# Hawk and sliding-window decoder step on 8 cores: gate products spread over the four 64x64 tiles of the array

**Trace summary.** How to read it: one execution, slowest core, us unless ns; L and a number is a source line. 1 busy time by engine, 2 the same in 40 slices (tenths; PEclk the granted TensorE clock), 3 DMA queues, 4 the chain that set the end, 5 groups by cost and what they waited for, 6 DMA issues and landing times.

```text
span 726.5 us, 9997 instructions; the slowest of 8 cores (721.5 to 726.5 us)
## 1 busy us (share of the span) xinstructions
PE 633.4 (87%) x3790; PEld 547.5 (75%) x3790; DVE 517.7 (71%) x753; ACT 385.9 (53%) x629; POOL 392.1 (54%) x272
## 2 busy tenths in 40 slices
PE   6896997998888889949499999999989969899894
PEld 6764775776666667738488888999989958788793
DVE  5977758877786886997978788630384885899303
ACT  5478585566648647754215444533454434566530
POOL 2636235526525533557424348888869652355593
PEclk9898999999999999989799999999999979999997
DMA  8900200200020022202154414343645431222211
GB/s 228 290 3 0 96 0 1 95 1 1 9 81 1 0 88 87 88 30 87 45 216 145 176 58 174 116 153 115 208 169 187 168 125 61 67 90 91 73 59 59
DMA packets 21263, 68.00 MB, mean 94 GB/s; under 512 B 4576, under 2 KB 6496, under 8 KB 20704
## 3 DMA queue, kind: packets, MB, share of 16 engines
q1 hardware_dynamic: 21216, 67.37, 27.4%
HBM read 63.91 MB, written 3.46 MB: 93 GB/s over the span
## 4 chain that ended last, share of the span: by engine, by line
PE 41%; DVE 31%; ACT 13%; issue 8%; POOL 4%; DMA 2%; DVEq 0%; SPq 0%; ACTq 0%; POOLq 0%
PE bank L467 11%; PE bank L660 11%; PE bank L513 10%; PE bank L482 6%; DVE aa L1124 3%; DVE tg L1176 3%; ACT P L836 2%; DVE uc L1099 2%; DVE w_raw L1006 2%; ACT aa L763 2%; DVE mn_lo L1143 2%; POOL m L1452 2%; POOL a L1446 2%; DMA x_raw<-in_x 2%; DVE h L1129 1%
## 5 line engine op out<-in xcount | busy, mean ns | idle before, releaser
L1415 POOL TENSOR_TENSOR w_lo<-w_raw,w_hi 128x1024 fp32r<-128x1024 f32 x82 | 207.6, 2543 | 108.4 <-ACT w_hi L744 94.2
L467 PE MATMUL bank<-x_hi,w_hi 128*128 128x420 f32 (+1 forms) x320 | 121.9, 381 | 7.7 <-DVE w_lo L1009 5.0
L467 PE MATMUL bank<-x_lo,w_hi 128*128 128x420 f32 (+1 forms) x320 | 115.3, 360 | 0.0
L467 PE MATMUL bank<-x_hi,w_lo 128*128 128x420 f32 (+1 forms) x320 | 115.2, 360 | 0.0
L744 ACT ACTIVATE w_hi<-w_raw 128x1024 fp32r<-128x1024 f32 x82 | 84.8, 1048 | 30.0 <-DVE w_raw L1006 29.5
L482 PE MATMUL bank<-uc,bd 64*64 64x416 f32 (+1 forms) x320 | 70.6, 563 | 29.8 <-DVE uc L1099 29.8
L1446 POOL TENSOR_TENSOR a<-aa 128x416 f32<-128x416 f32 (+1 forms) x40 | 35.7, 892 | 107.7 <-ACT bank L764 107.7
L467 PEld LDWEIGHTS bank<-x_hi,w_hi 128*128 128x128 f32 x320 | 62.6, 196 | 33.9 <-issue 29.1
L1099 DVE SCALAR_TENSOR_TENSOR uc<-bank,prm,uc 128x416 f32<-128x416 f32 (+1 forms) x120 | 77.1, 643 | 2.6
L758 ACT ACTIVATE thr<-bank,dvp 128x416 f32<-128x416 f32 (+1 forms) x40 | 24.1, 602 | 82.0 <-PE bank L482 81.9
L482 PEld LDWEIGHTS bank<-uc,bd 64*64 64x64 f32 x320 | 20.4, 141 | 60.8 <-DVE uc L1099 34.9
(11 more groups left out here) (202 smaller groups left out, 1613.5 us busy)
## 6 DMA issues: line engine op xcount, KB each, us to landing
w_raw<-in_w SPq DMA_DIRECT2D x90, 512.0 KB, 3.6
x_raw<-in_x SPq DMA_DIRECT2D x8, 840.0 KB, 6.7
mn_raw<-in_mem_T SPq DMA_DIRECT2D x2, 1024.0 KB, 6.0
x_raw<-in_x SPq DMA_DIRECT2D x2, 784.0 KB, 5.8
x_res<-in_x_res SPq DMA_DIRECT2D x1, 1552.0 KB, 8.9
mem<-in_mem_T SPq DMA_DIRECT2D x1, 1024.0 KB, 9.4
ks<-in_cache_k SPq DMA_DIRECT2D x2, 512.0 KB, 6.5
vs<-in_cache_v SPq DMA_DIRECT2D x2, 512.0 KB, 7.5
```

What stands on the lines that cost most here:

```text
L467: last = mm(U[n % 3][:, 0:w], a[i][:, k, :], b, start=(k == 0 and q == 0), stop=(k == KT - 1 and q == 2))
L1415: tt(dst, raw, hi.bitcast(F32), ALU.subtract).then_inc(done, 1)
```

**Starting point.**

| | before |
|---|---|
| median of 3 runs | 728.49 us (728.19 to 734.2) |
| profiled execution | 728.27 us, span of its slowest core 726.5 us |
| busy, share of the span: PE / DVE / ACT / POOL | 87% / 71% / 53% / 54% |
| products of 64x64 (L482): records, mean of one | 320, 563 ns |
| first tanh (L758): count, mean of one | 40, 602 ns |
| stretch 120 to 260 us: PE busy in each 20 us | 17.8, 17.6, 17.9, 17.3, 17.6, 18.0, 17.5 |
| the same: DVE busy | 16.7, 16.4, 14.9, 15.9, 15.6, 15.3, 14.9 |
| the same: ACT busy | 12.7, 10.8, 16.1, 11.2, 9.3, 16.2, 12.1 |
| the same: granted clock | 1.00, 1.00, 1.00, 0.91, 0.91, 1.00, 0.91 |

**Task.**

```python
D_RNN, N_BLOCKS, BLOCK_W = 1024, 16, 64

def block_diag(u, w):                      # 16 blocks of 64x64
    ub = u.reshape(u.shape[:-1] + (N_BLOCKS, BLOCK_W))
    return jnp.einsum('btnc,ncd->btnd', ub, w).reshape(u.shape)

def rglru(u, h0, wa, ba, wx, bx, lam):
    r = jax.nn.sigmoid(block_diag(u, wa) + ba)      # the recurrence gate
    i = jax.nn.sigmoid(block_diag(u, wx) + bx)      # the input gate
    log_a = -LRU_C * r * jax.nn.softplus(-lam)
    a = jnp.exp(log_a)
    bterm = jnp.sqrt(-jnp.expm1(2.0 * log_a)) * (i * u)
    # h[t] = a[t] * h[t-1] + bterm[t]

hn = rmsnorm(x, norm_g[l])
u, g_main, q_mem, g_mem = jnp.split(hn @ w_in[l], [...], axis=-1)
uc, cbuf = causal_conv(u, conv0[l], conv_w[l], conv_b[l])   # 4 taps
y, h_last = rglru(uc, h0[l], ...)
```

**Modification.** The recurrence gate's two products move off the diagonal: features 0 to 63 are written to partitions 64 to 127 of GR, features 64 to 127 to partitions 0 to 63. The four products of a step then use four different 64x64 tiles of the array. The input gate's stay where they were. ScalarE's first tanh, which reads GR, is cut into two instructions of 64 partitions each; each reads one half of the bank and writes the other half of thr, which puts the features back in place. The bias row of that gate is laid out on the host with its halves swapped. All work behind thr is as before.

```diff
--- before.py
+++ after.py
@@ -475,11 +475,13 @@
                 pe.wait_ge(uc_ready, q + 1)
                 if q >= 2:
                     pe.wait_ge(q2_ready, q - 1)
+
+
                 x = m.uc[q % 5]
                 for g in range(2):
                     for r in range(2):
-                        e = slice(64 * r, 64 * r + 64)
-                        last = mm((GR, GI)[g][q % 2][e, 0:w], m.bd[e, i, g, :], x[e, 0:w], start=True, stop=True)
+                        e, o = slice(64 * r, 64 * r + 64), 64 * (r ^ 1 ^ g)
+                        last = mm((GR, GI)[g][q % 2][o:o + 64, 0:w], m.bd[e, i, g, :], x[e, 0:w], start=True, stop=True)
                 last.then_inc(g_done, 1)
 
             def over_partitions(event, x, ready):
@@ -755,7 +757,10 @@
                 act.wait_ge(g_done, q + 1)
                 if q >= 2:
                     act.wait_ge(act_done, q - 1)
-                f(thr[:, 0:w], GR[q % 2][:, 0:w], ACT.Tanh, bias=par(2), scale=0.5).then_inc(act_own, 1)
+                for r in range(2):
+                    e, o = slice(64 * r, 64 * r + 64), slice(64 - 64 * r, 128 - 64 * r)
+                    last = f(thr[e, 0:w], GR[q % 2][o, 0:w], ACT.Tanh, bias=m.dvp[o, i, 2:3], scale=0.5)
+                last.then_inc(act_own, 1)
                 f(GI[q % 2][:, 0:w], GI[q % 2][:, 0:w], ACT.Tanh, bias=par(3), scale=0.5)
                 act.wait_ge(act_own, q + 1)
                 if q >= RING_A:
@@ -1643,7 +1648,8 @@
     x_t = a["x_prompt"][0].T
     shared = dict(w=weight_items(inputs), mem_T=by_partition(a["mem_prompt"][0].T), lru_wa=a["lru_wa"], lru_wx=a["lru_wx"],
                   sinks=a["sinks"], sink8=a["sinks"].reshape(2, KT).T)
-    rows = [a["conv_w"][0], a["conv_b"], a["lru_ba"], a["lru_bx"], a["lru_lambda"], a["norm_g"], a["kv_norm_g"][None], a["mem_norm_g"], a["final_g"][None]]
+    other_half = lambda b: b.reshape(KT, 2, 64)[:, ::-1].reshape(1, D)
+    rows = [a["conv_w"][0], a["conv_b"], other_half(a["lru_ba"]), a["lru_bx"], a["lru_lambda"], a["norm_g"], a["kv_norm_g"][None], a["mem_norm_g"], a["final_g"][None]]
     maps = []
     for c in range(CORES):
         own = dict(shared)
```

**Predicted.** Two close limits in the recurrence: TensorE and a two-step loop through the engines. Gains of 2.5 us in each of three middle chunks, some 3 last, at most 1 first: 11 to 12, less a third, 8 us: 720.5 us, range 711 to 730.

**After the run.** Change in run time: +1.4%.

| | before | after |
|---|---|---|
| median | 728.34 us | 740.83 us |
| ratio of the times | | 1.0145, 95% interval 1.009 to 1.0199 |
| profiled execution: spans of the cores | 721.5 to 726.5 us | 730.4 to 736.9 us |
| products of 64x64, one step at full clock | 1.61 us | 0.93 us |
| first to last gate products (median of 8 cores) | 37.1 to 325.9 us | 37.2 to 336.6 us |

The kernel became 1.45% slower, outside the range that was forecast and on the other side. On the median core the change took 735.1 us, the kernel before 723.6 us in the series of the first experiments.

A forecast was written before the change was run, and what follows sets the result against it.

The forecast's parts named there:

- The tiles: Gate products of each recurrence step: four tiles run in two rounds, 0.9 us instead of 1.61, 28 us of TensorE's time.
- The price of the split: First tanh on ScalarE: two half-partition instructions take 1.0 us instead of 0.50, 0.5 us more a step on the loop.
- the loop's own saving, credited in every step: Two-step loop through the engines: 0.2 us shorter in two steps; gain 0.15 us in five steps of eight, 0.6 in three.
- The loop: Gate products at 173.75 through the scan to the next taps' end: about 12.6 us, against 12.7 for TensorE's two steps.
- The clock: TensorE idling more: clock falls to 0.91; with waits moved to VectorE, about a third off the 11 to 12 us gain.
- The other side: Tiles don't overlap and ScalarE's 0.5 us lengthens the loop 0.25 a step: about 737 us; slower by over 1%, chance 0.10.

**Why the prediction was wrong.**

**The main cause.** The kernel took 740.8 us instead of 728.3 because the first tanh, cut into two instructions of 64 partitions, lengthens ScalarE's work by 0.70 us a step in a loop through all engines that already limited the recurrence. With the four tiles by themselves the kernel took 728.0 us (ratio to before 0.9977), so without the split nothing is lost; with the split put into the kernel before by itself it took 748.2 us (1.0251). The tiles then take some 8 us off the split's 18 (1.0251 less 1.0145, times 728), not enough.

The split works directly, through ScalarE's longer work, and through TensorE's waits, which it lengthens and behind which the granted clock is low. The two were told apart by spare matmuls that fill the longest of these waits, in the median of the 8 cores' spans. There the split, put on top of the four tiles, cost 13.9 us (721.2 to 735.1), and 10.9 us with waits filled in both kernels (717.0 to 727.9). So ScalarE's longer work is the main part, and the low clock adds about 3 us to it.

**The tiles: right.** The prediction said that the gate products of a step fall from 1.61 to 0.9 us. They took 0.93 at full clock. By the Trainium skill, page "TensorEngine Tiling (Array Packing)", Key Properties, tiles operate independently; the trace agrees, for two products that read the same partitions too.

**The price of the split: mis-sized.** The prediction put it at 0.5 us a step, the spacing of two full instructions. It was 0.70 (from the first tanh to the exponential 1.69 us instead of 0.99). An instruction of 64 partitions lasts 599 ns, one of 128 lasts 602; and where full ones overlap their successor by 0.1 us, the first half doesn't. The Trainium skill, page "ScalarE: Activation LUTs", What ACT_TABLE_LOAD costs, gives about 280 ns + 0.833 ns for each element of a row for an ACTIVATE of 128 partitions with a pointer bias, an estimate of 627 ns at 416 elements, and an overlap of about 93 ns back to back. The trace agrees roughly on the full instructions (602 ns, overlap 0.1 us), while the first half shows no overlap (0.60 us long, the second half starts 0.62 us after it). With 0.70 added and 0.68 taken away the loop gets no shorter at all, where the prediction had it 0.2 us shorter in two steps.

**The step that failed: the loop's own saving, credited in every step.** The prediction took the loop to hold one set of gate products and one tanh in every two steps (0.7 us less, 0.5 us more). It credited 0.15 us in five steps of each eight, where the loop limits, and 0.6 us in the other three, where TensorE does: 2.5 us of gain in a chunk of eight steps. Instead a chunk took 3.2 us more (60.1 to 63.3, mean of the second and third chunk, median of the cores). Four of the eight steps carry it: two rose from 14.8 to 16.2 us, the next two from 16.8 to 18.4; the other four changed by 0.2 in all.

In the first of these pairs the gate products are not on the path at all, and the tanh is on it twice. Around the square roots ScalarE works without a break: squares, a table load, the roots, a table load, then the functions of two blocks whose gate products have long been ready. ScalarE of the changed kernel there, with TensorE's gate products and VectorE's small product among its rows (core 1; rows of other work are left out):

```profile
162.00 1.59 ACT L728 ACTIVATE sq<-x_raw 128x1680 f32<-128x1680 f32 x1
163.12 0.93 PE L484 MATMUL bank<-uc,bd 64*64 64x416 f32 x8
...
163.61 1.28 ACT L782 ACT_TABLE_LOAD   x1
164.91 1.60 ACT L782 ACTIVATE q<-q 128x1664 f32<-128x1664 f32 x1
166.52 1.28 ACT L762 ACT_TABLE_LOAD   x1
167.82 1.22 ACT L762 ACTIVATE thr<-bank,dvp 64x416 f32<-64x416 f32 x2
168.75 0.93 PE L484 MATMUL bank<-uc,bd 64*64 64x416 f32 x8
168.94 0.56 ACT L764 ACTIVATE bank<-bank,dvp 128x416 f32<-128x416 f32 x1
169.51 0.73 ACT L768 ACTIVATE aa<-thr,dvp 128x416 f32<-128x416 f32 x1
170.15 0.68 ACT L769 ACTIVATE bank<-thr,dvp 128x416 f32<-128x416 f32 x1
170.78 0.68 ACT L776 ACTIVATE uc<-bank,prm 128x416 f32<-128x416 f32 x1
171.36 1.59 ACT L728 ACTIVATE sq<-x_raw 128x1680 f32<-128x1680 f32 x1
172.88 1.93 DVE L1129 TENSOR_TENSOR aa<-aa,keep 128x2 f32<-128x2 f32 x1 [4.68 <-POOL m L1457]
172.98 1.22 ACT L762 ACTIVATE thr<-bank,dvp 64x416 f32<-64x416 f32 x2
...
179.40 1.66 PE L484 MATMUL bank<-uc,bd 64*64 64x416 f32 x8 [4.92 <-DVE uc L1104]
```

The gate products at 163.12 are done at 164.05, but their tanh starts at 167.82: faster gate products can't help, and each longer tanh counts in full, 2 x 0.70 us. VectorE then waits 4.68 us for GpSimd and TensorE 4.92 us for the taps. Over such a stretch of two steps the time was 14.8 us both in the kernel before and with four tiles and an uncut tanh, and 16.2 in the changed kernel, with TensorE's waits filled or not. Behind that wait of 4.92 us and TensorE's next one the clock is low, in the next pair. With the waits filled that pair took 17.0 us, against 16.0 in the kernel before with its waits filled, so 1.6 us of loss there became 1.0; where the 1.0 comes from stays open.

The loop was also read too short. In the kernel before (core 4) the prediction counted about 12.6 us from the gate products at 173.75 to the end of the taps behind the next scan, against 12.7 for two steps of TensorE. Those taps end at 187.79, after 14.0 us: two additions on VectorE for the next norm lie between, 1.6 us, which the count seems to leave out.

```profile
182.72 1.01 DVE L1032 TENSOR_TENSOR sq<-sq 128x840 f32<-128x840 f32 x1
183.76 0.59 DVE L1033 TENSOR_TENSOR sq<-sq 128x420 f32<-128x420 f32 x1
...
185.77 2.02 DVE L1099 SCALAR_TENSOR_TENSOR uc<-bank,prm,uc 128x416 f32<-128x416 f32 x3
```

Only one pair in four was near TensorE's 12.7 us before the change (13.4, and 12.7 with waits filled); the others took 14.8 to 16.8. So TensorE was the limit in two steps of eight and not in three, and there the tiles gained 1.4 us with waits filled (12.7 to 11.3) and nothing in the changed kernel as it is (13.5).

**The clock: named, but far too small.** The prediction took off a few microseconds for it and for moved waits. Between the first and the last gate products TensorE's granted clock was at the lower level (0.5 of full speed, 1.2 GHz) for 70 us instead of 22 (median of the cores). The changed kernel waited 3.8 to 4.9 us for the taps where the kernel before waited 2.0 to 2.5. Behind these waits the gate products took 1.66 us instead of 0.93, and over all 40 steps a projection took 5.3 us in the mean instead of 5.0. The Trainium skill, page "TensorE: Matmul & The Clock Gate", Part 1, says that the gate follows how busy the array has been; the traces agree. With spare matmuls in the longest waits the low clock fell to 31 us and the ratio from 1.0145 to 1.0069, about 5.5 us; the same spare matmuls in the kernel before gave 3.6 us. In the median of the 8 cores' spans, which moves less from run to run, they gave the changed kernel 7.2 us (735.1 to 727.9) and the kernel before 1.2 (723.1 to 721.9). So of a net loss of about 11.5 us in that measure 6.0 remain with waits filled in both kernels, and the other half goes with the low clock: about 3 us more for the split, and about 2.5 us less gain from the tiles (2.4 instead of 4.9). By itself it does not make the kernel slower: with four tiles and an uncut tanh the low clock held for 58 us, and nothing was lost.

**Where TensorE's 27 us went.** With one tanh of 128 partitions and four tiles, 0.67 us less in 40 steps brought nothing that shows in the slowest core's time (728.0 us), and 2.4 us in the median of the cores' spans. TensorE's waits before the gate products grew by 11 us (30 to 41 us, median of the cores), and its projections by 12 us (0.30 us in each of 40) through the low clock. With those waits filled the same kernel took 721.3 us. In the median of the cores' spans that is 4.9 us less than the kernel before with its waits filled: so much the tiles bring here once the clock is up. The rest was slack, which other engines' waits turned into idle time.

**The other side: right outcome, partly the right reason.** The prediction gave as the way to a slower kernel that the tiles would not overlap, with 737 us. They did overlap; ScalarE's part of that way was enough by itself, while the low clock, with which about half of the net loss goes, had no part in it. Its chance of 0.10 was too low.

**What to carry to other kernels.**

Halving the partitions of a ScalarE instruction halves nothing: two halves cost as much as two whole ones, here 0.70 us more on a step of about 7 us. A layout that needs them must save more than that on the same path. Before TensorE's work is shortened beside a nearly equal loop of other engines, look for the stretches in which ScalarE or VectorE works without a break, since there only their own time counts. And TensorE's saved time, once it becomes waiting of 3 to 5 us in one piece, can be paid again as low clock in the matmuls behind it; so can a wait that a longer instruction on another engine causes.

**What was not expected of the hardware.**

ScalarE's instructions on 128 partitions start 0.1 us before their predecessor ends (173.28 + 0.61 ends at 173.89, the next starts at 173.78). With halves that overlap is lost in part. With the halves left in place the two together lasted 1.22 us, the tanh behind them started at 202.46 (they ended at 202.44) and the exponential at 203.06 (the tanh ended at 203.04): 0.85 us more in all. With the halves crossed, as in the change, the tanh behind them overlaps (182.25, they end at 182.35), and the exponential doesn't (182.82, the tanh ends at 182.81): 0.70 us more. These starts would fit an instruction that waits for the one before it to end where its first partition differs from that of the last read or write in the same memory. That is a guess from these few rows; no run tests it.

Filling TensorE's waits with matmuls that nobody reads made the kernel before faster, by 0.5% (interval 0.27 to 0.73%), or 1.2 us in the median of the 8 cores' spans. Its low clock fell from 22 to 14 us.
